# Moving GpSimd's gate products and state copies to VectorE and ScalarE in a hybrid decoder layer, with finer score products and moved value projections

## The edit

- The two gate products of a head (KT and QT, 128x512) go from GpSimd to VectorE. They stand between the attention masks of the half.
- The seven scaled state copies of a head (SGB, 128x128) go from GpSimd to ScalarE, as activations with a scale per partition. Those of c stand ahead of the gate's SiLU, those of d behind the square of c's output.
- GpSimd keeps the carried state (no longer formed in half 7, where nobody reads it) and the weight loads, which now follow one another without gates and states between them.
- In half 7 each `xa` of four banks becomes two of two banks, half of them in the slot of an output projection.
- In half 0 the two value projections go from slots 1 and 5 to slots 4 and 7.
- At the start, the second half of the rotary angle tables goes behind the first norm on VectorE, and the first weight load waits for the sixth piece of x in place of the seventh.

```diff
@@ slots
     if hi == 7:
-        xa, wo = [("xa", h) for h in range(4)], [("wout", 2, m) for m in range(4)]
-        return [v[0], xa[0], wo[0], v[1], xa[1], wo[1], xa[2], wo[2], xa[3], wo[3]]
+        xa, wo = [("xa", p) for p in range(8)], [("wout", 2, m) for m in range(4)]
+        return [v[0], xa[0], [wo[0], xa[1]], v[1], xa[2], [wo[1], xa[3]], xa[4], [wo[2], xa[5]], xa[6], [wo[3], xa[7]]]
     if hi == 0:
-        return [None, v[0], None, None, None, v[1], None, None, None, None]
+        return [None, None, None, None, v[0], None, None, v[1], None, None]
@@ pe_program
-    def xa(h):
-
-        if h == 0:
+    def xa(p):
+
+        h, part = divmod(p, 2)
+        if p == 0:
             pe.wait_ge(*T["in_xk"].at(0))
         w = [weight(("xq", 2 * h + k)) for k in range(2)]
-        for b in range(4):
+        for b in (2 * part, 2 * part + 1):
...
-                    pe.wait_ge(*T["pool_state"].at((i, c - 1)))
+                    pe.wait_ge(*T["act_state"].at((i, c - 1)))
@@ act_program
+    def hg_states(i):
+        t, j = T["act_state"], i % 2
+        for c in range(7):
+            act.wait_ge(*T["dve_state"].at((i, c)))
+            if c == 0:
+                act.wait_ge(*T["pe_hg"].at(("o", i - 2)))
+            act.activation(out=M.SGB[j][:, c, :], in_=M.ST[c % 4][:, :], func=AF.Identity, scale=M.LG[j][:, c * 64 + 63:c * 64 + 64]).then_inc(*t.tick((i, c)))
+        P.lg[j].back(i, t)
...
         hg_silu("q", b)
         half_squares(hi, [4, 5])
         if hi > 0:
+            hg_states(c)
             hg_silu("g", c)
             half_squares(hi, [6, 7])
             att_sq(hi - 1)
@@
         if hi == 1:
             norm_root(*SUMS[hi])
             hg_o2(c)
+            hg_states(d)
...
         if hi > 1:
             hg_o2(c)
+            hg_states(d)
         hg_ln(a)
...
@@ dve_program
             elif c >= 4:
-                dve.wait_ge(*T["pool_state"].at((i, c - 4)))
+                dve.wait_ge(*T["act_state"].at((i, c - 4)))
             elif c == 0:
-                dve.wait_ge(*T["pool_state"].at((i - 1, 6)))
+                dve.wait_ge(*T["act_state"].at((i - 1, 6)))
...
+    def hg_gate(i):
+        j, t = i % 2, T["dve_gate"]
+        dve.wait_ge(*T["act_gate"].at(("p", i)))
+        dve.wait_ge(*P.kt[j].take(("kt", i), ("am", i - 2)))
+        dve.tensor_tensor(out=M.KT[j][:, :], in0=M.TH[j][:, :], in1=M.EN[j][:, :], op=ALU.mult).then_inc(*t.tick())
...
+        dve.tensor_tensor(out=M.QT[j][:, :], in0=M.SQ[j][:, :], in1=M.LG[j][:, :], op=ALU.mult).then_inc(*t.tick())
...
         swa_mask(n0, 1)
+        hg_gate(a)
         slot(hi, 4)
...
         swa_mask(n1, 0)
+        hg_gate(b)
...
-    for k in range(8):
+    for k in range(4):
         tables(0, k)
...
     scaled("n1", 0, ALL, M.X[0], M.H1[0])
+    for k in range(4, 8):
+        tables(0, k)
     rope("k", 0)
@@ pool_program
         for key in lst[0:6]:
             load(key)
-        if hi > 0:
-            hg_states(c)
-            hg_states(d)
         for key in lst[6:8]:
             load(key)
-        if hi > 0:
+        if 0 < hi < 7:
             hg_carry(c)
             hg_carry(d)
         if hi == 1:
             mem_squares()
-        for key in lst[8:10]:
+        for key in lst[8:]:
             load(key)
-        hg_gate(a)
-        for key in lst[10:14]:
-            load(key)
-        hg_gate(b)
-        for key in lst[14:]:
-            load(key)
...
-    pool.wait_ge(*T["in_x06"].at(0))
+    pool.wait_ge(*T["in_x05"].at(0))
```

More of the change, by code:

```diff
@@ L260, in slots, with works @@
     return v + q[0:3] + [None] + q[3:7]
+def works(hi, s):
+    work = slots(hi)[s]
+    return work if isinstance(work, list) else [work] if work else []
 def ring_units(hi):
     lst = []
[L266 to L270, removed]
+    for s in range(10):
+        for work in works(hi, s):
+            if work[0] == "kv":
+                lst += [("kv", 2 * work[1] + k) for k in range(2)]
+            elif work[0] == "xa":
+                lst += [("xq", work[1] + k) for k in range(2 if work[1] % 2 == 0 else 0)]
+            elif work[0] != "hv":
+                lst.append(work)
     return lst
@@ L321, in __init__ @@
             "pe_sum", "pe_proj", "pe_att", "pe_hg",
-            "act_sq", "act_r", "act_copy", "act_exp", "act_gate", "act_sin", "act_set",
+            "act_sq", "act_r", "act_copy", "act_exp", "act_gate", "act_sin", "act_set", "act_state",
             "dve_h", "dve_x", "dve_rope", "dve_ang", "dve_mask", "dve_mix", "dve_scan", "dve_state", "dve_copy", "dve_set",
-            "pool_gate", "pool_state", "pool_sq",
+            "dve_gate", "pool_state", "pool_sq",
         ):
@@ L547, in xa @@
             PS[pb].fill(("xa", h, b), T["pe_proj"])
-        for k in range(2):
-            done(("xq", 2 * h + k))
-        if h == 3:
+        if part == 1:
+            for k in range(2):
+                done(("xq", 2 * h + k))
+        if p == 7:
             P.w[4].back("xk", T["pe_proj"])
@@ L591, in slot @@
     def slot(hi, s):
[L592 to L602, removed]
+        for work in works(hi, s):
+            if work[0] == "hv":
+                hg("v", work[1])
+            elif work[0] == "wout":
+                wout(*work[1:])
+            elif work[0] == "kv":
+                kv(work[1])
+            elif work[0] == "xa":
+                xa(work[1])
+            else:
+                qkv(*work)
     def slot_swap(hi, s):
-        work = slots(hi)[s]
-        if work and work[0] in ("k", "qr"):
-            swap(*work)
+        for work in works(hi, s):
+            if work[0] in ("k", "qr"):
+                swap(*work)
     def hg_T(i):
@@ L1095, in slot @@
     def slot(hi, s):
[L1096 to L1106, removed]
+        for work in works(hi, s):
+            if work[0] == "hv":
+                hg_v(work[1])
+            elif work[0] == "v":
+                va_copy(work[1])
+            elif work[0] == "kv":
+                kv_copy(work[1])
+            elif work[0] == "xa":
+                xa_copy(work[1])
+            elif work[0] != "wout":
+                qc_copy(*work)
     def kv_copy(p):
@@ L1110, in kv_copy, with xa_copy @@
             copy_out(M.KV[:, 2 * p:2 * p + 2, :].rearrange("p a b -> p (a b)"), ("kv", p))
[L1112 to L1121, removed]
+    def xa_copy(p):
+        h, b = p // 2, 2 * (p % 2)
+        s = ASLOT[2 * b]
+        if h == 0:
+            for k in range(2):
+                act.wait_ge(*P.w[s + k].take("a", held(s + k)))
+        pb = P.bank["xa", h, b]
+        act.wait_ge(*PS[pb].full(("xa", h, b)))
+        act.copy(out=M.W[:, s:s + 2, h * MEM:(h + 1) * MEM], in_=M.PS[pb][:, :].rearrange("p (a b) -> p a b", a=2)).then_inc(*T["act_copy"].tick(("xa", h, b)))
+        PS[pb].back(("xa", h, b), T["act_copy"])
     def xb_copy(h):
@@ L1224, in act_program @@
     hg_kdt(15)
+    hg_states(14)
     att_sq(7)
@@ L1228, in act_program @@
     hg_o2(14)
+    hg_states(15)
     xb_copy(0)
@@ L1323, in kv_copy, with xa_copy @@
             evict(M.KV[:, 2 * p:2 * p + 2, :].rearrange("p a b -> p (a b)"), ("kv", p))
[L1325 to L1331, removed]
+    def xa_copy(p):
+        h, b = p // 2, 2 * (p % 2) + 1
+        s = ASLOT[2 * b]
+        if h == 0:
+            for k in range(2):
+                dve.wait_ge(*P.w[s + k].take("a", held(s + k)))
+        evict(M.W[:, s:s + 2, h * MEM:(h + 1) * MEM], ("xa", h, b), lambda ps: ps[:, :].rearrange("p (a b) -> p a b", a=2))
     def xb_copy(h):
@@ L1447, in hg_out @@
         P.sg[j].back(i, t)
+    def hg_gate(i):
[3 more added lines that the diff above has]
+        dve.tensor_tensor(out=M.KT[j][:, :], in0=M.TH[j][:, :], in1=M.EN[j][:, :], op=ALU.mult).then_inc(*t.tick())
+        P.kt[j].fill(("kt", i), t)
+        P.th[j].back(i, t)
+        P.en[j].back(i, t)
+        dve.wait_ge(*P.qt[j].take(("qt", i)))
+        dve.tensor_tensor(out=M.QT[j][:, :], in0=M.SQ[j][:, :], in1=M.LG[j][:, :], op=ALU.mult).then_inc(*t.tick())
+        P.qt[j].fill(("qt", i), t)
+        P.sq[j].back(i, t)
     def hg_scan(i):
@@ L1489, in slot @@
     def slot(hi, s):
[L1490 to L1496, removed]
+        for work in works(hi, s):
+            if work[0] == "wout":
+                wout(*work[1:])
+            elif work[0] == "kv":
+                kv_copy(work[1])
+            elif work[0] == "xa":
+                xa_copy(work[1])
     def slot_rope(hi, s):
-        work = slots(hi)[s]
-        if work and work[0] in ("k", "qr"):
-            rope(*work)
+        for work in works(hi, s):
+            if work[0] in ("k", "qr"):
+                rope(*work)
     def half(hi):
@@ L1702, in load @@
         P.w[s].fill(key, T["w%d" % s])
[L1704 to L1725, removed]
     def hg_carry(i):
@@ L1779, in pool_program @@
         load(("xo", u))
-    hg_states(14)
     for u in range(2, 6):
         load(("xo", u))
-    hg_states(15)
     for m in range(8):
```

## What the kernel has to compute

```python
h = rms_norm(x); q_a,k_a,v_a,q_r,f_r,i_r,g_r = split(h @ w_in)
A = sliding_window_sink_attention(rotary(q_a), rotary(k_a), v_a)      # window 128
# HGRN2, 4 heads of 128, chunks of 64 tokens:
f = lb + (1 - lb) * sigmoid(f_r); key = 1 - f; qf = silu(q_r); b = cumsum(log f) in the chunk
o = (qf * exp(b)) @ state + tril((qf * exp(b)) @ (key * exp(-b)).T) @ i_r
state = exp(b_last) * state + (key * exp(b_last - b)).T @ i_r
R = rms_norm_head(o) * gain * silu(g_r)
x = x + concat(rms_norm(A), R) @ w_out
x = x + cross_attention(rms_norm(x), rms_norm(mem)) @ w_xo            # 4 heads of 256
x = x + swiglu(rms_norm(x));  y = rms_norm(x)
```

## The kernel as it stood

| what | before |
|---|---|
| time, median of 3 runs | 1005.34 us (1003.9 to 1005.96) |
| profiled execution: time, span | 1001.46 us, 1000.3 us |
| busy: TensorE, VectorE, ScalarE, GpSimd | 931.4, 485.8, 428.0, 196.7 us |
| mixer of halves 0 to 7 in the trace | about 39 to 350 us |
| a VectorE product of 128x512 f32, one of them in PSUM (line 1387) | 0.691 us |
| a ScalarE square of 128x512 f32 (line 953) | 0.619 us |

### Profiler output for the unedited kernel

The page is one execution under the profiler, slowest core; times in us unless marked ns, Lnnn a source line. Parts: engine busy times, 40 slices in busy tenths (PEclk is TensorE's granted clock), DMA queues, the critical chain, the costliest instruction groups (busy, mean ns, idle before and its releaser), DMA issues.

```text
span 1000.3 us, 17171 instructions; the slowest of 8 cores (996.4 to 1000.3 us)
## 1 busy us (share of the span) xinstructions
PE 931.4 (93%) x5180; PEld 454.9 (45%) x5270; DVE 485.8 (49%) x840; ACT 428.0 (43%) x767; POOL 196.7 (20%) x343
## 2 busy tenths in 40 slices
PE   3888989999999689899999999999999999999996
PEld 0444555455455244344444444444444444444444
DVE  4258677597575764456465211343112343221377
ACT  4478867977777546455543111000111000111343
POOL 4055353453443441100012100000000000000000
PEclk9988999999999899999999999999999999999998
DMA  7993478544552584300028322221222321000026
GB/s 148 180 212 111 84 125 237 105 68 115 112 80 60 105 138 75 53 1 1 1 42 127 63 43 34 39 38 28 43 36 30 50 37 28 1 1 1 1 108 230
DMA packets 41559, 74.89 MB, mean 75 GB/s; under 512 B 3968, under 2 KB 9856, under 8 KB 41344
## 3 DMA queue, kind: packets, MB, share of 16 engines
q0 software_dynamic: 25488, 45.82, 29.4%
q1 hardware_dynamic: 15984, 27.96, 8.7%
HBM read 109.48 MB, written 9.44 MB: 119 GB/s over the span
## 4 chain that ended last, share of the span: by engine, by line
PE 83%; DVE 5%; issue 5%; ACT 4%; DMA 2%; SPq 1%; POOL 0%; DVEq 0%; ACTq 0%; POOLq 0%
PE PS L913 30%; PE PS L494 15%; PE PS L440 11%; PE PS L796 6%; PE PS L582 5%; PE PS L883 4%; PE PS L453 3%; PE PS L416 2%; DVE X L1680 1%; DVE H L1300 1%; DVE PT L1461 1%; DMA T<-pos 1%; PE PS L704 1%; DMA W<-wu 1%; PE PS L527 1%
## 5 line engine op out<-in xcount | busy, mean ns | idle before, releaser
L913 PE MATMUL PS<-HTF,W 128*128 128x512 bf16 x1379 | 303.2, 379 | 2.2 <-DVE HTF L1300 0.7
L913 PEld LDWEIGHTS PS<-HTF,W 128*128 128x128 bf16 x1408 | 137.7, 98 | 167.2 <-issue 1.4
L1265 ACT ACTIVATE GS<-PS 128x512 f32<-128x512 f32 x88 | 52.5, 597 | 345.6 <-PE PS L913 345.5
L1701 POOL DMA_DIRECT2D W<-wu x174 | 93.2, 546 | 528.8 <-PE PS L913 188.1
L1653 DVE TENSOR_TENSOR HID<-PS,GS 128x512 bf16<-128x512 f32 x88 | 60.9, 692 | 232.7 <-PE PS L913 232.2
L440 PE MATMUL PS<-H,W 128*128 128x512 bf16 x554 | 136.5, 386 | 11.2 <-DVE H L1300 7.8
L1387 DVE TENSOR_TENSOR X<-PS,X 128x512 f32<-128x512 f32 x96 | 66.3, 691 | 95.4 <-PE PS L494 58.4
L494 PE MATMUL PS<-HID,W 128*128 128x512 bf16 x471 | 103.5, 379 | 0.5
L440 PEld LDWEIGHTS PS<-H,W 128*128 128x128 bf16 x576 | 53.9, 98 | 73.7 <-issue 19.8
L494 PEld LDWEIGHTS PS<-HID,W 128*128 128x128 bf16 x480 | 47.0, 98 | 56.6
L1723 POOL TENSOR_SCALAR SGB<-ST,LG 128x128 bf16<-128x128 f32 x112 | 46.3, 413 | 83.8 <-DVE ST L1423 70.4
(11 more groups left out here) (137 smaller groups left out, 1040.2 us busy)
## 6 DMA issues: line engine op xcount, KB each, us to landing
W<-wu POOLq DMA_DIRECT2D x158, 256.0 KB, 5.7
X<-xT SPq DMA_DIRECT2D x12, 1024.0 KB, 12.6
yT<-X SPq DMA_DIRECT2D x6, 1024.0 KB, 4.3
W<-wu POOLq DMA_DIRECT2D x16, 224.0 KB, 3.4
X<-xT SPq DMA_DIRECT2D x8, 256.0 KB, 7.9
yT<-X SPq DMA_DIRECT2D x8, 256.0 KB, 2.4
T<-pos SPq DMA_DIRECT2D x4, 256.0 KB, 7.2
MEMX<-memT SPq DMA_DIRECT2D x1, 1024.0 KB, 39.4
```

What stands on the lines that cost most here:

```text
L913: mm = pe.matmul(M.PS[pb][:, :], lhsT=w[:, c * 128:(c + 1) * 128], rhs=M.HTF[g][:, c, :], start=c == 0, stop=c == 7)
L1701: pool.dma_start(out=dst, in_=M.wu[unit_of(key), :, 0:n]).then_inc(*T["w%d" % s].tick())
```

## Measured

Run time went up by 2.7%.

The changed kernel takes 1032.21 us (median; 1031.74 us at the fastest) against 1005.65 us for the kernel before, a ratio of 1.0269 (95% interval 1.0245 to 1.0292): slower by about 27 us.

A forecast was written before the change was run, and what follows sets the result against it. TensorE, busy for 93% of the span, was taken as the bound, so only its idle time in the mixer could be won: 6 + 1 + 3 - 3 - 1.5 = 5.5 us, from 1005.3 to 999.8 us, range 992 to 1008 us.

The forecast's parts named there:

- 10 us won: In TensorE's idle time in the mixer: 6 us of idle and 1 us of clock in half 7, 3 us in half 2.
- 4.5 us lost on ScalarE: In the odd halves TensorE waits for ScalarE, which takes 14 state copies per half: 3 us in half 1, 1.5 us in 3 and 5.
- Half 7 was to win 7 us: Gates on VectorE end the collision with norm products; with smaller bank pairs, 6 us of 10.5 us idle and 1 us of clock.
- half 2 was to win 3 us: In half 2 weight loads no longer stand behind gates on GpSimd: 3 us of TensorE's 4.5 us idle time.
- the ring of four: In the mixer, VectorE's recurrence can run only four states ahead of ScalarE; no separate size given.
- The price of a copy: State copies on ScalarE: up to 0.365 us each, 14 per half, about 5 us.
- The strongest way to the other side: ScalarE binds in halves 1 to 6, delaying attention's exponentials 3 us a half: 18 us cost, near 1013 us; chance of slower 0.23.
- The start was not even: Start and half 0 were to come out even, since the tables moved behind the norm hold up the rotary copy instead.

## Afterwards

### Why the prediction was wrong

The prediction summed 10 us won (half 7: 6 us of idle time and 1 us of clock; half 2: 3 us) against 4.5 us lost on ScalarE and forecast 999.8 us. Measured were 1032.2 us, 27 us slower than before.

**Main cause, shown.** The scaled state copies on ScalarE cost 35.3 us: with them alone put back on GpSimd the changed kernel took 996.9 us. (A half is a stage of the mixer of about 40 us; c and d are the two recurrence heads that are finished in it.) Most of that is not the time of the copies (0.394 us each on ScalarE, 0.417 us on GpSimd before) but a loop between three engines that each run in program order. VectorE's recurrence has four state buffers, so it stops after the fourth state until ScalarE has copied the first; over halves 1 to 7 it stood still for 48.1 us for these copies, where it had waited about 3.5 us for GpSimd. ScalarE has the copies of head d behind the SiLU of d's gate, which waits for TensorE's projection; TensorE gets to that projection only after the state updates of d, which wait for the PSUM banks that c's recurrence holds (13.8 us of waits over the mixer, 1.0 us with the copies on GpSimd). GpSimd, doing the copies before, had never held the recurrence up for longer than 0.2 us at a time. With seven state buffers in place of four, and the order and the work left as they were, the kernel took 1009.6 us, 22.6 us less: that part is the ring. With the copies of both heads placed earlier on ScalarE, and four buffers, it took 1014.9 us, 17.3 us less; the two were not run together.

**The gains were near.** Half 7 was to win 7 us, since VectorE's norm products would no longer run beside GpSimd's gates, and half 2 was to win 3 us, since the weight loads would no longer stand behind the gates. With the copies on GpSimd and the rest of the change kept, half 7 came down from 62.3 to 56.2 us (6.1) and half 2 from 42.4 to 39.3 us (3.1). TensorE's waits for weights in half 2 fell from 3.6 to 1.1 us. Half 7's share of the finer `xa` products was not taken apart from that of the gates. That all parts but the copies won 9 us, near the forecast 10, is partly luck: half 1 (1.7 us) and halves 3 and 5 (0.9 and 0.8 us) got shorter too, and the start (2.0 us) and the rest behind half 7 (1.4 us) longer. In half 7 of the changed kernel two norm products took 1.41 us where they had taken 6.10 us beside GpSimd's gates, and over halves 1 to 7 the attention masks fell from a mean of 649 to 452 ns (with the copies on GpSimd). The Trainium skill, page "SBUF — State Buffer", section "SBUF: two separate sides", says that a VectorE instruction with two SBUF inputs and a GpSimd instruction that reads SBUF contend for one port pair by an exclusive lock, and that the loser blocks for the whole instruction. The trace agrees: both groups have two SBUF inputs, and both got faster when GpSimd's gates were gone.

**The step that failed is the loss on ScalarE, put at 4.5 us; it measured 35.3 us.** It was taken as a question of occupancy: 5 us of copies in a half of 40 us with 33 us of work, so a loss in the odd halves only (3 us in half 1, 1.5 us in halves 3 and 5), where the sum came near the length. Halves 1 to 6 each lost 3.9 to 6.4 us against the kernel with the copies on GpSimd, the even ones like the odd ones, and half 7 lost 6.4 us, while ScalarE stayed idle for 7 to 10 us of each of halves 1 to 6 (in halves 2 and 3 it was busy for 36.0 us of 45 and 34.7 of 42). The prediction named the ring of four, and gave the recurrence's wait at it no price; that wait was 48.1 us. It should have asked at which place of ScalarE's program the copies stand, and what the instructions ahead of them wait for.

**The price of a copy was near.** It was put at up to 0.365 us, 5 us a half, and measured 0.394 us, 5.5 us a half. The Trainium skill, page "ScalarE: Activation LUTs", section "Rules for kernel authors", budgets about 0.3 us per activation and 0.83 ns per element; for 128 elements an estimate by that page is 0.41 us, and the trace agrees.

**The strongest way to the other side had the right direction and half the size.** It said that ScalarE binds in halves 1 to 6 at 3 us a half, 18 us in all, near 1013 us. Halves 1 to 6 lost 25 us against before (237.6 to 262.5 us, sums of the stage medians) and 31.5 us against the kernel with the copies on GpSimd (231.0 us). Its mechanism was the wrong way round: it let the copies wait for the recurrence, but they waited 3.8 us for it over halves 1 to 7, and the recurrence 48.1 us for them.

**ScalarE's own load is the smaller part.** With seven buffers the copies on ScalarE still cost 12.7 us against GpSimd (1009.6 to 996.9 us). In half 5 the first exponentials of the attention then started 1.97 us after their score product, against 0.78 us. TensorE's waits in halves 1 to 7 were 8.5 us longer (21.5 against 13.0 us); that ScalarE's load explains all of the 12.7 us is read from the traces and was not taken apart by a run. Moving the copies ahead on ScalarE helped little for c alone (1029.4 us): VectorE still waited 35.9 us for copies, most of it for those of d. With both heads' copies ahead that wait was 13.5 us and the kernel took 1014.9 us. In both runs TensorE waited 6.6 to 6.7 us more at the norm's sums, for squares that the copies had pushed back.

**The clock took part of it.** The mean granted clock fell from about 0.986 to 0.974. By (1 - clock) times the span, about 14 us of full-speed work were withheld before and about 27 us after, so up to 13 us of the loss come from products at 1.2 GHz: in half 5, eight products that take 1.89 us at 2.4 GHz took 3.02 us after a wait of 2.17 us (granted clock 0.66 from 253 to 258 us, 1.00 in the 8 us before). It is an upper bound, since some of the low-clock time was idle time. With seven buffers the clock was back at 0.986, and with the copies on GpSimd too, so the 12.7 us between these two are not the clock. Between the changed kernel and the one with the copies on GpSimd the clock comes to 13 us by the same sum and TensorE's waits in halves 1 to 7 to 19 us (32.4 against 13.0 us), together about 33 of the 35.3 us, an estimate from these rows.

**The start was not even.** It was to come out even because the tables moved behind the norm hold up the rotary copy of k. They did: TensorE began its first projection earlier (at 19.09 us, before at 21.38 us), and then waited 2.9 us at the product that swaps k's halves. But the next 16 projection products took 4.69 us, part of them at the low clock (0.83 and 0.82 from 25 to 35 us, 1.00 before the change, where the 15 of them that the trace holds took 3.40 us), and half 0 began 2.2 us later than before (41.7 against 39.5 us). The rows of the slowest core:

```profile
19.09 4.34 PE L448 MATMUL PS<-H,W 128*128 128x512 bf16 x8 [3.67 <-DMA W<-wu]
...
28.88 0.58 PE L490 MATMUL PS<-KA,CB 128*128 128x512 bf16 x1 [2.88 <-ACT KA L1003]
29.54 4.69 PE L448 MATMUL PS<-H,W 128*128 128x512 bf16 x16
```

### What to carry to other kernels

When work moves to another engine, price it by its place in that engine's program, not by the engine's free share: list what the instructions ahead of it wait for, and how far its producer can run ahead before a ring of buffers stops it. An engine that does little else (GpSimd here) follows its producer at once, which was worth more here than a shorter instruction; if the work must move, deepen the ring first, and place the consumer ahead of anything that waits for the engine which the producer holds up. Here each of the two by itself gave back 22.6 and 17.3 us, and neither came under the 1005.6 us of the kernel before. Parts of one change should be priced apart: here a part that won 9 us was hidden under one that cost 35 us.

### What the runs showed of the hardware

Taking GpSimd's two-input gate products away sped up VectorE's masks from 649 to 452 ns each though the masks were not touched, and made room for 28 gate products of 0.686 us in halves 1 to 7 without a longer VectorE: its busy time over the span went from 485.8 us to 480.9 us.

After waits of TensorE of 2.17 and 1.37 us in half 5 the granted clock was 0.66 (253 to 258 us) and 0.72 (262 to 268 us), and groups of eight products took 3.02 and 3.46 us in place of 1.89 us. In the kernel before, the same half (228 to 265 us) had run at a granted clock of 1.00.
